# A hybrid Hyena / mLSTM block with a mixture of experts: the last expert pair's down products behind its gate products, with a new tail and one more early weight tile

### What is the reference?

```python
D_MODEL, SEQ, N_EXPERTS, EXPERT_FF, CAP_FACTOR = 1024, 512, 16, 2048, 2

def ec_moe(h, w_router, w_gate, w_up, w_down):
    B, L, D = h.shape
    cap = CAP_FACTOR * L // N_EXPERTS                 # 64 tokens for each expert
    aff = jax.nn.softmax((h @ w_router).astype(jnp.float32), axis=-1)
    g, idx = lax.top_k(jnp.swapaxes(aff, 1, 2), cap)
    xs = jax.vmap(lambda hb, ib: hb[ib])(h, idx)
    a = jnp.einsum('becd,edf->becf', xs, w_gate)
    u = jnp.einsum('becd,edf->becf', xs, w_up)
    ye = jnp.einsum('becf,efd->becd', jax.nn.silu(a) * u, w_down) * g[..., None].astype(h.dtype)
    return jax.vmap(lambda ib, yb: jnp.zeros((L, D), yb.dtype).at[ib.reshape(-1)].add(yb.reshape(-1, D)))(idx, ye)

x = x + g1 * rmsnorm(y, post_norm1[li])               # y: the token mixer's output
h2 = modulated_norm(x, pre_norm2[li], sh2, sc2)
y2 = ec_moe(h2, w_router[li], w_exp_gate[li], w_exp_up[li], w_exp_down[li])
x = x + g2 * rmsnorm(y2, post_norm2[li])              # the output
```

### What was edited?

Six things are done at once. (1) `OWN_HOME` gives the first pair two tiles outside the ring, one in `moe` and one in `yacc`; the one in `moe` is loaded once the mixer's heads are done, and small tiles of the router move from `moe` to `fr` for it. (2) `keep_busy` adds ten identity products, whose results nobody reads, between the router's steps. (3) In the last pair the order is gate and up products of both experts, then the down products of both (`LAST`); the turns of the second expert's hidden layer stand between the first expert's down products, that layer goes to `hdl`, and its down products go to bank 2. (4) Eight accumulator products (`accumulator`) copy `yacc` by an identity matrix into the banks of the last scatter (`SCATTER_BANK`), seven of them ahead of it; the scatter's products add to them there, so the eight additions on VectorE go. (5) Squares are taken half row tile by half row tile out of the banks, the roots' table is loaded earlier, VectorE multiplies by the gate out of the banks and adds the residual, and GpSimd and the scaled copy on ScalarE have no part in the tail any more. (6) The last row tile is stored in two halves.

```diff
+        hdl = moe[:, 0:1024].rearrange("p (b n) -> p b n", b=2)
...
+
+        OWN_HOME = {NSLOT - 1: moe[:, 1024:5120], NSLOT: yacc[:, :]}
...
-        keep = moe[:, 1280:1280 + NSQ * E]
-        mks = moe[:, 1424:1424 + NSQ * E]
+        keep = fr[:, 3216:3216 + NSQ * E]
+        mks = fr[:, 3360:3360 + NSQ * E]
...
+        LAST = [t for t in TILES if t[0] != "d"] + [t for t in TILES if t[0] == "d"]
+
+        SCATTER_BANK = [6, 7, 0, 1, 4, 3, 5, 2]
+        LAST_DOWN = 2
...
-            return i if first and i < NSLOT else (i - 1) % NSLOT
+            return i if first and i < NSLOT - 1 else (i - 2) % NSLOT
...
-            def expert_tile(i, pair):
-                kind, st = TILES[i]
+            def expert_tile(i, pair, order=TILES):
+                kind, st = order[i]
...
-                if i == NSLOT and first:
-                    dst, loaded = yacc[:, :], d_extra
+                if first and i in OWN_HOME:
+                    dst, loaded = OWN_HOME[i], d_own[i]
...
@@ -419,16 +426,19 @@
             expert_tile(3, 0)
             sp.wait_ge(S["v_grow"], 2)
             sp.dma_start(wr.rearrange("p (a b) e -> p a (b e)", b=2), A["w_router"][0].rearrange("(a p b) e -> p a (b e)", p=P, b=2)).then_inc(d_wr, 16)
+            sp.wait_ge(S["p_num"], NH * NLT)
+            sp.wait_ge(S["v_hn"], NLT)
+            expert_tile(NSLOT - 1, 0)
             sp.wait_ge(S["p_w"], len(DONE))
             expert_tile(4, 0)
             expert_tile(5, 0)
             expert_tile(6, 0)
             sp.wait_ge(S["p_lg"], NLT)
-            expert_tile(7, 0)
             expert_tile(NSLOT, 0)
-            for i in range(NSLOT):
+            expert_tile(NSLOT + 1, 0)
+            for i in range(NSLOT - 1):
                 used(i, 0)
-                expert_tile(i + NSLOT + 1, 0)
+                expert_tile(i + NSLOT + 2, 0)
             for i in range(NSLOT + 1, NTI):
                 used(i, 0)
                 expert_tile((i + NSLOT) % NTI, 0 if i + NSLOT < NTI else 1)
...
             for i in range(NTI - NSLOT):
-                used(i, NPAIR - 1)
-                expert_tile(i + NSLOT, NPAIR - 1)
...
+                used(i, NPAIR - 1, LAST)
+                expert_tile(i + NSLOT, NPAIR - 1, LAST)
+
+            for c in range(NLT - 1):
+                sp.wait_ge(S["v_res"], c + 1)
                 sp.dma_start(out[0, c * P:(c + 1) * P, :], y3[:, c, :]).then_inc(d_out, 16)
-            sp.wait_ge(d_out, 16 * NLT)
+            for half in range(2):
+                h = slice(half * CH, (half + 1) * CH)
+                sp.wait_ge(S["v_res"], NLT + half)
+                sp.dma_start(out[0, (NLT - 1) * P:L, h], y3[:, NLT - 1, h]).then_inc(d_out, 16)
+            sp.wait_ge(d_out, 16 * (NLT + 1))
...
@@ -503,11 +514,6 @@
             g.memset(yacc[:, :], 0.0).then_inc(S["g_ms"], 1)
             with pool.Fori(1, NPAIR) as j:
                 combination(j, False)
-
-            pool.wait_ge(S["a_y0"], 1)
-            g.tensor_tensor(y3[:, 0, :], y3[:, 0, :], g2p[:, :], ALU.mult).then_inc(S["g_y0"], 1)
-            pool.wait_ge(S["g_y0"], 1)
-            g.tensor_tensor(y3[:, 0, :], y3[:, 0, :], x3[:, 0, :], ALU.add).then_inc(S["g_y0"], 1)
...
+            def keep_busy(b, n):
+
+                take(b)
+                for _ in range(n):
+                    mm(B[b][:, :], idn, cst[:, 0:CH], start=True, stop=True)
...
             logits(3)
+            keep_busy(0, 1)
...

+            keep_busy(0, 7)
             pe.wait_ge(S["v_th"], 1)
...
             before = sums.rearrange("p (e n) -> p e n", n=NSQ)[:, :, 0:NSQ - 1]
             mm(ranks, ones, before, start=False, stop=True).then_inc(S["p_rk"], 1)
+            keep_busy(2, 2)
             pe.wait_ge(S["v_slot"], 2)
...
                 def ring_tile(kind, st):
-                    i = TILES.index((kind, st))
-                    if first and i == NSLOT:
-                        pe.wait_ge(d_extra, 16)
-                        return yacc[:, :]
+                    i = (LAST if last else TILES).index((kind, st))
+                    if first and i in OWN_HOME:
+                        pe.wait_ge(d_own[i], 16)
+                        return OWN_HOME[i]
...
                     for q in range(4):
+                        if last and e2 == 1 and q == 1:
+                            pe.wait_ge(S["v_yacc"], 8 * jm + 8)
+                            weights_turned()
+                        if last and e2 == 1 and q in (2, 3):
+                            accumulator(q - 2)
                         wg = ring_tile("g", 4 * e2 + q).rearrange("p (k n) -> p k n", k=2)
                         wu = ring_tile("u", 4 * e2 + q).rearrange("p (k n) -> p k n", k=2)
...
                             for n in range(4):
                                 cols = slice(n * CH, (n + 1) * CH)
+                                if last and e2 == 1 and (q, k, n) == (0, 0, 3):
+                                    pe.wait_ge(S["a_hdt"], 2 * jm + 4)
                                 flags = dict(start=(q == 0 and k == 0), stop=(q == 3 and k == 1))
...
@@ -1050,20 +1078,37 @@
                 def down(e2):

                     turned = S["v_hdt" if e2 else "a_hdt"]
+                    src = hdl if last and e2 else hdt
+                    own = last and e2 == 1
+                    bank = LAST_DOWN if own else 5
                     for q in range(4):
                         if q % 2 == 0:
                             pe.wait_ge(turned, 2 * jm + 2 + q // 2 + 1)
-                        if q == 0 and not (first and e2 == 0):
+                        if q == 0 and not (first and e2 == 0) and not own:
                             pe.wait_ge(S["a_ye"], 4 * jm + 4 + 2 * e2)
                         wd = ring_tile("d", 4 * e2 + q).rearrange("p (k n) -> p k n", k=4)
                         at = 0 if q % 2 else CAP
                         for k in range(4):
                             for half in range(2):
-                                x = mm(B[5][CAP * half:CAP * (half + 1), :],
-                                       hdt[:, q // 2, k * P + at:k * P + at + CAP],
+                                x = mm(B[bank][CAP * half:CAP * (half + 1), :],
+                                       src[:, q // 2, k * P + at:k * P + at + CAP],
                                        wd[:, k, half * CH:(half + 1) * CH],
                                        start=(q == 0 and k == 0), stop=(q == 3 and k == 3))
                         x.then_inc(S["p_dn"], 1)
+                        if last and e2 == 0 and q == 0:
+                            pe.wait_ge(S["a_pwt"], jm + 2)
+                            turn(1, 0)
+                        if last and e2 == 0 and q == 1:
+                            turn(1, 1)
+                            accumulator(2)
+                        if last and e2 == 0 and q == 2:
+                            accumulator(3)
+                        if own and q == 0:
+                            accumulator(4)
+                        if own and q == 2:
+                            accumulator(5)
+                            pe.wait_ge(S["a_ye"], 4 * jm + 6)
+                            accumulator(6)

                 gate_up(0)
                 if first:
@@ -1073,24 +1118,29 @@
                     turn(0, 0)
                     scatter(jm, range(6, 8))
                 turn(0, 1)
+                if last:
+                    gate_up(1)
+                    down(0)
+                    down(1)
+                    return
                 down(0)

                 gate_up(1)
-                pe.wait_ge(S["g_sel"], 2 * jm + 4)
-                for c in range(NLT):
-                    x = tr(B[4][:, c * P:(c + 1) * P], pw[:, c, :], idn)
-                x.then_inc(S["p_pwt"], 1)
-                if not last:
-                    pe.wait_ge(S["v_sel"], 4 * jm + 12)
-                    if not first:
-                        pe.wait_ge(S["v_yacc"], 8 * jm + 8)
-                    gather_half(jm, 1)
+                weights_turned()
+                pe.wait_ge(S["v_sel"], 4 * jm + 12)
+                if not first:
+                    pe.wait_ge(S["v_yacc"], 8 * jm + 8)
+                gather_half(jm, 1)
                 pe.wait_ge(S["a_pwt"], jm + 2)
                 turn(1, 0)
-                if not last:
-                    gather_half(jm, 0)
+                gather_half(jm, 0)
                 turn(1, 1)
                 down(1)
+
+            def accumulator(n):
+
+                c, half = divmod(n, 2)
+                mm(B[SCATTER_BANK[n]][:, :], idn, y3[:, c, half * CH:(half + 1) * CH], start=True, stop=False)

             def scatter(jm, ns):

@@ -1109,7 +1159,15 @@
             with pe.Fori(0, NPAIR - 2) as jm:
                 expert_pair(jm, False, False)
             expert_pair(NPAIR - 2, False, True)
-            scatter(NPAIR - 1, range(2 * NLT))
+            pe.wait_ge(S["a_ye"], 4 * NPAIR - 1)
+            for n in range(2 * NLT):
+                c, half = divmod(n, 2)
```

(126 more changed lines are left out.)

### What did one profiled run look like?

The page is one execution under the profiler, slowest core; times in us unless marked ns, Lnnn a source line. Parts: engine busy times, 40 slices in busy tenths (PEclk is TensorE's granted clock), DMA queues, the critical chain, the costliest instruction groups (busy, mean ns, idle before and its releaser), DMA issues.

```text
span 1375.4 us, 12966 instructions
## 1 busy us (share of the span) xinstructions
PE 1230.3 (89%) x5360; PEld 534.3 (39%) x5360; DVE 309.5 (23%) x601; ACT 186.7 (14%) x377; POOL 35.2 (3%) x58
## 2 busy tenths in 40 slices
PE   6899999999996999989798988989989898897985
PEld 2444454456463334325234332423423433242331
DVE  3634301737333101201111020110102002010215
ACT  3400010013330101102001010100101101010102
POOL 2000010000000100000000000000000000000001
PEclk9999999999997999999999999999999999999998
DMA  9733422262216999999999999999999999999991
GB/s 352 274 122 122 147 97 94 91 243 99 89 71 280 425 428 428 427 428 427 427 429 429 428 428 428 430 428 428 428 428 430 428 428 428 428 432 426 427 417 63
DMA packets 44504, 456.08 MB, mean 332 GB/s; under 512 B 6048, under 2 KB 6160, under 8 KB 16570
## 3 DMA queue, kind: packets, MB, share of 16 engines
q1 hardware_dynamic: 43826, 455.46, 79.3%
q10 hardware_dynamic: 264, 0.11, 0.0%
q0 software_dynamic: 384, 0.07, 0.0%
HBM read 453.53 MB, written 2.10 MB: 331 GB/s over the span
## 4 chain that ended last, share of the span: by engine, by line
PE 61%; DMA 30%; DVE 5%; issue 2%; ACT 2%; SPq 1%; DVEq 0%; ACTq 0%
DMA ring<-in_w_exp_up 28%; PE B L1062 16%; PE B L666 6%; PE B L1038 6%; PE B L1039 6%; PE B L899 4%; PE B L990 4%; PE B L758 3%; PE B L1104 2%; PE B L825 2%; PE B L716 2%; DMA ring<-in_pos 2%; PE B L1047 1%; PE B L576 1%; PE B L615 1%
## 5 line engine op out<-in xcount | busy, mean ns | idle before, releaser
L1038 PE MATMUL B<-ring,moe 128*64 128x512 f32 x1024 | 468.8, 612 | 78.2 <-DMA ring<-in_w_exp_up 65.6
L1039 PE MATMUL B<-ring,moe 128*64 128x512 f32 x1024 | 467.3, 613 | 0.0
L1038 PEld LDWEIGHTS B<-ring,moe 128*64 128x64 f32 x1024 | 141.0, 141 | 234.9 <-issue 213.6
L1062 PE MATMUL B<-ring,moe 128*64 128x512 f32 x1008 | 220.6, 595 | 0.0
L1830 DVE TENSOR_TENSOR moe<-moe,B 64x512 f32<-64x512 f32 x64 | 43.8, 685 | 734.3 <-ACT moe L1317 733.0
L1039 PEld LDWEIGHTS B<-ring,moe 128*64 128x64 f32 x1024 | 140.9, 141 | 146.3 <-issue 146.3
L1062 PEld LDWEIGHTS B<-ring,moe 128*64 128x64 f32 x1008 | 71.1, 137 | 138.2 <-issue 136.2
L1317 ACT ACTIVATE moe<-B 64x512 f32<-64x512 f32 x64 | 37.9, 592 | 503.5 <-PE B L1039 502.3
L666 PE MATMUL B<-ring 128*128 128x512 f32 x192 | 84.1, 595 | 0.0
L1104 PE MATMUL B<-moe 128*128 128x512 f32 x128 | 64.4, 618 | 9.8 <-DVE yacc L1823 7.9
L990 PE MATMUL B<-moe,xl 128*128 128x128 f32 x448 | 55.0, 281 | 0.0
(11 more groups left out here) (303 smaller groups left out, 790.8 us busy)
## 6 DMA issues: line engine op xcount, KB each, us to landing
ring<-in_w_exp_gate SPq DMA_DIRECT2D x64, 2048.0 KB, 25.2
ring<-in_w_exp_up SPq DMA_DIRECT2D x64, 2048.0 KB, 27.9
ring<-in_w_exp_down SPq DMA_DIRECT2D x63, 2048.0 KB, 27.0
ring<-in_w_mod SPq DMA_DIRECT2D x12, 2048.0 KB, 8.2
ring<-in_w_in SPq DMA_DIRECT2D x6, 2048.0 KB, 7.9
ring<-in_w_out SPq DMA_DIRECT2D x2, 2048.0 KB, 7.8
xl<-in_x SPq DMA_DIRECT2D x1, 2048.0 KB, 21.6
ring<-in_pos SPq DMA_DIRECT2D x1, 2048.0 KB, 26.1
```

The costliest lines, as they stand in the source:

```text
L1038: mm(gate, lhs, wg[:, k, cols], **flags)
L1039: x = mm(up, lhs, wu[:, k, cols], **flags)
L1062: x = mm(B[5][CAP * half:CAP * (half + 1), :], hdt[:, q // 2, k * P + at:k * P + at + CAP], wd[:, k, half * CH:(half + 1) * CH], start=(q ...
```

### What were the times without the change?

| what | value |
|---|---|
| time of the profiled execution | 1377.64 us |
| span of its trace | 1375.4 us |
| TensorE products busy | 1230.3 us, 89% of the span |
| gate and up products (128x512, 2048 of them) | 612 to 613 ns each, overlapped |
| down products (128x512, 1008 of them) | 220.6 us busy, 595 ns each, overlapped |
| half-row addition on VectorE out of a bank (128x512) | 684 ns each |
| reciprocal of a column; full-row operation on VectorE (128x1024) in the tail | 0.15 us; 1.28 us |
| DMA over the span | 332 GB/s on average, HBM read 453.53 MB |

### What did the forecast say?

Where the change acts, the weight stream was taken to bound the kernel. Extra tile 4.9, warmer TensorE 1 and shorter tail 13.5 sum to 19.4 us, from 1379.5 to 1360 us; range 1354 to 1366 us.

### Did it help?

The edit saved 1.1% of the run time.

The changed kernel takes 1364.21 us (1361.27 to 1365.48), the kernel before on the same chip 1380.13 us; the ratio is 0.9886 (0.9867 to 0.9905), 15.9 us less. The profiled execution took 1361.27 us, the fastest of the four, with a span of 1359.3 us, 16.1 us under the 1375.4 us of before.

The account below looks back on a forecast made before the run.

Parts of the forecast that it names:

- The early tile: Ahead of the experts: a tenth tile loads in the idle stretch, so the weight stream ends 4.9 us earlier.
- The identity products: Before the first gather: added products keep TensorE warmer, at most 1.7 us gained, counted as 1 us.
- That TensorE keeps up: Last pair, down tiles last: 3.7 us per tile plus small products against 4.9 us of transfer, one tile's products left.
- The cool clock that the range allowed for: In the last down products: a cool clock would cost 4 to 6 us.
- 14.76 us of down products: Tail of the kernel before: part of the 34.9 us after the last byte; only 3.7 us would remain there.
- The closing: After the last products: copy and first scatter product 1.2 us, squares and gating some 14 us, last half-row store 2.5 us.
- The feared dry stream in the last pair: Last pair: ring slots freed late, eight down tiles (39 us) unhidden after gate products, about 1399 us; chance of slower 0.02.
- the stream's two terms: Weight stream's end: 4.9 us from the extra tile and 1 us from a warmer TensorE before the first gather.
- the tail: From the last byte to the program's end: 21.5 us instead of 34.9 us, 13.5 us less.

### Why was the prediction right, and where its terms were not?

The main cause of the 15.9 us has two parts of nearly one size: the weight stream, which ends earlier, and the closing, the stretch from the last down product to the program's end, which is shorter. With the early tile and the identity products alone the kernel took 1372.1 us (ratio 0.9951, 6.8 us less). With the last pair's new order on top it took 1370.8 us (0.9937, some 1.9 us more). What then remains to the changed kernel's 0.9886, 0.51 points or 7.0 us, are the accumulator products and the closing that they serve; the closing takes 24.8 to 24.9 us in the trace of every kernel with the old one and 17.9 to 18.0 us in every kernel with the new one.

**The early tile, forecast at its full transfer of 4.9 us: mis-sized.** The tile does load while the DMA engines have little else to do, but without it the changed kernel took only 1.5 us more (1365.7 us). From its first reload (the first load into a slot that the experts' products have freed) to its end the stream lasts 898.4 to 898.6 us without the tile and 895.3 to 897.2 us with it, so 1.2 to 3.3 us are gained. The rest is given back some 35 us after the first reload: with one ring slot still holding a tile that is used late, only seven reloads are under way (seven times 4.9 us are 34 us), and SyncE, which reloads in order, waits until the first pair's second down tile is used. No run changed the list of reloads; that the tile causes the stop is shown by leaving it out. DMA issues of the changed kernel:

```profile
463.69 0.33 SPq L413 DMA_DIRECT2D ring<-in_w_exp_gate  x1
475.01 0.33 SPq L413 DMA_DIRECT2D ring<-in_w_exp_up  x1
```

The stream that began at about 439 us runs dry by then; the DMA share is 0.90 and 0.86 in the two stretches around 475 us, and 1.02 and 1.00 with the early tile left out. How long this stop lasts depends on the first expert's down products: they took 13.88 us in the three traces in which the tile brought some 3 us, and 15.58 us, with the granted clock at 0.50 (1.2 GHz) at their start, in the three in which it brought less than 2 us, and the second down tile was released 1.7 us later. The code there is the same and so are TensorE's waits just ahead (2.1 and 0.7 us), so part of the tile's worth is the luck of one execution; the changed kernel's profiled execution, the fastest of its four, is one of the lucky ones.

**The identity products, forecast at 1 us and at most 1.7 us: too low by the traces, and not resolved by the time.** Without them the kernel took 1.4 us more (1365.7 us), with an interval of over 2 us to either side. From the issue of the load that waits for the router's logits to the first reload the traces show 26.5 us in five kernels with the identity products and 27.3 us in a sixth, but 28.7 us in the kernel before (412.99 to 441.7 us) and 29.4 us in the changed kernel without them (414.04 to 443.5 us): 1.5 to 2.9 us. Before, the granted clock was 0.50 (1.2 GHz) from 410 to 430 us while TensorE did a few small products (6.7 of 20 us busy); with them it is 1.00 (2.4 GHz) from 420 us on, and the first two gather quarters take 4.01 us instead of 5.87 us, or 6.59 us where the identity products alone are left out. The Trainium skill, "TensorE: Matmul & The Clock Gate", section "What's actually happening", says "the default state is throttled, and activity releases the throttle"; the trace agrees. Windows of the kernel before:

```profile
410.00:420.00 10.00, 3.99 (x18) 3.23 (x18) 6.22 (x25) 2.56 (x6) 0.00 (x0) 0.50 1.01 429
420.00:430.00 10.00, 2.72 (x10) 2.35 (x11) 6.97 (x23) 0.00 (x0) 1.98 (x3) 0.50 1.01 430
```

**That TensorE keeps up, and only one tile's products, 3.7 us, follow the last byte: the step that failed.** In the changed kernel the last down product ends 7.4 us behind the stream's end (1341.3 against 1333.9 us; the end is the point to which the DMA shares of its last, thinning microseconds add up). This length is called the lag here. Two things were left out. TensorE is not released with the stream: with the new order and no accumulator products it waits for the last tile until 1338.2 us, 2.7 us after the stream's end at 1335.5 us, and is done 6.4 us after that end. This release is spread out: the DMA share thins through 0.77, 0.58, 0.12 and 0.04 over four microseconds. The Trainium skill, "DMA: Bandwidth & Descriptors", section "Why a DMA increments its semaphore by 16 and not by 1", says that a transfer's engines finish independently and the semaphore counts them; the thinning agrees with that. And the accumulator products cost another 1.0 us, for two of them, 1.92 us, stand right ahead of the last tile's products; with seven of the eight left out the lag is 6.4 us again. The cool clock that the range allowed for had no part in it: the granted clock was 1.00 in these products.

**What the order brings.** It was to hide most of 14.76 us of down products, all of them counted behind the last byte. But they began at 1335.9 us, 4.4 us ahead of the stream's end, and what an order can win is the lag: with the early tile and the identity products it is 7.8 us in the old order and 6.4 us in the new one, 1.4 us for the order that names the change. With the accumulator products in the kernel it brings more: with the old order put back the changed kernel took 1369.3 us, 5.0 us more, its lag 12.6 us instead of 7.4 us. So the order pays mainly by making room for them.

**The closing, forecast at 1.2 + 14 + 2.5 = 17.7 us: right in its sum, 18.0 us measured, by parts that offset one another.** Copy and first scatter product took 1.8 us (1341.3 to 1343.1 us), not 1.2 us; squares, gating and row results 12.6 us (to 1355.7 us), not 14 us; the last half-row store, to the end of the span, 3.6 us, not 2.5 us. The old closing, 24.8 us, held eight additions of 0.69 us, in whose place the new one has eight gate products of 0.69 us, and on VectorE two full-row operations for each of three row tiles, where the new one has a single one for each of four. Two of the old ones took 3.22 and 3.25 us while GpSimd worked on another row tile, against 1.28 and 1.23 us alone. Timeline of the kernel before:

```profile
1363.02 2.34 POOL L508 TENSOR_TENSOR yacc<-yacc,g2p 128x1024 f32<-128x1024 f32 x1 [147.72 <-ACT yacc L1353]
...
1363.21 3.22 DVE L1366 SCALAR_TENSOR_TENSOR yacc<-yacc,col,g2p 128x1024 f32<-128x1024 f32 x1
1365.44 3.20 POOL L510 TENSOR_TENSOR yacc<-yacc,xl 128x1024 f32<-128x1024 f32 x1
1366.47 3.25 DVE L1880 TENSOR_TENSOR yacc<-yacc,xl 128x1024 f32<-128x1024 f32 x1
...
1369.83 1.28 DVE L1366 SCALAR_TENSOR_TENSOR yacc<-yacc,col,g2p 128x1024 f32<-128x1024 f32 x1
```

That is (3.22 - 1.28) + (3.25 - 1.23) = 4.0 us of the 6.8 us by the rows (1.23 us is the last such addition alone); no run took GpSimd alone out of the closing, so this share is read from the rows and not shown by a run. The Trainium skill, "SBUF — State Buffer", section "Who interferes with whom", names a port pair that VectorE and GpSimd share under an exclusive lock; these rows agree, for each of the two operations ends 1.1 us after the GpSimd operation beside it (1366.43 after 1365.36 us, 1369.72 after 1368.64 us).

**The feared dry stream in the last pair** did not come: the DMA share is 1.01 from 1000 to 1320 us and 0.99 from 1320 to 1330 us.

So the sum came out 4 us optimistic (1360 against 1364.2 us), inside its range. In the profiled executions the stream's end moved by 6.4 us where 5.9 us were forecast (3.1 us of it by an earlier first reload, of which 0.9 us stand ahead of the router and are not the change's, and 3.3 us by a shorter stream), and the tail by 9.7 us (35.1 to 25.4 us) where 13.5 us were forecast: the shortfall is the 3.7 us by which the products behind the last byte were sized too short. That the stream's two terms come out near their sum is partly luck: the early tile brought less than forecast, the identity products more, and the 0.9 us came on top.

One thing is not settled. Added to the kernel before, the early tile and the identity products bring 6.8 us; taken out of the changed kernel singly, they cost 1.5 and 1.4 us. By the traces 2.5 us of the 6.8 us are a shorter lag in the old order (10.3 to 7.8 us), while in the new order the lag hardly moves: 7.4 us, and 7.4 or 7.7 us with the identity products or the early tile left out. Of the 2.5 us, 1.2 us are turns and down products at half the clock near the stream's end, which only the kernel before shows; TensorE was as idle just ahead of them in both kernels (busy for 1.42 of 4.00 us), so why the clock fell in one and not in the other stays open.

### What carries over to other kernels?

When one engine's stream of loads sets the pace, an extra preloaded tile need not be worth its transfer, here 1.2 to 3.3 of 4.9 us: look for the next place at which the queue of reloads waits for a tile that is used late, for the stream can run dry there. Before reordering work to hide it behind the transfers, count as its gain no more than the old order's lag behind the stream, not the work's length, and add to the new order's lag the time from the last bytes to the release. The path from the last product to the last store is paid in full: it was 6.8 to 7.0 us shorter in every kernel with the new closing. And where two kernels differ by 1 to 2 us, one trace of each does not tell the change from the luck of the clock: compare their stretches too.

### What did the runs show of the hardware?

- The last tile's release came 2.7 us after the point to which its thinning DMA shares add up (1335.5 to 1338.2 us with the new order and no accumulator products).
- A full-row VectorE operation took 3.22 us beside GpSimd and 1.28 us alone.
- The same products behind the same waits (2.1 and 0.7 us) ran at a granted clock of 1.00 in some executions and began at 0.50 in others: those of the first expert's four down tiles took 13.88 or 15.58 us.
- Five waits of 0.8 to 1.3 us between down tiles left TensorE's granted clock at 1.00 in the kernel with the new order and no accumulator products.
